# One named table set for logarithm and exponential on ScalarE, in a hybrid decoder step

## The diff under test

A call names ScalarE's set `natural_log_exp_and_others` in five places: after the first Silu, ahead of the logarithms of the q and k norms, ahead of the exponentials that open the mixers, after the sigmoids of the gates, and after the loop over the expert windows. The functions, their operands and their order stay as they are.

```diff
--- before.py
+++ after.py
@@ -53,6 +53,7 @@
 ESLOT = 6
 EXW = 3 * D * FF // P
 EPS = 1e-6
+LN_EXP = "natural_log_exp_and_others"
 NEG = -1.0e30
 
 C_Z, C_A, C_B, C_XBC, C_DT, C_GATE = 1536, 2048, 2052, 2056, 4616, 4632
@@ -549,6 +550,7 @@
             for m in range(KT):
                 pair = ZC[:, 12:28, :].rearrange("p (a m) n -> p m a n", a=2)[:, m]
                 act(pair, pair, ACT.Sigmoid).then_inc(S("gate_read"), 1)
+            nc.scalar.preload_act_table_set(LN_EXP)
             e.wait_ge(S("merged"), KT)
             for k in range(KT):
                 e.wait_ge(S("x2"), k + 1)
```

## The program it belongs to

```python
def _rms_norm(x, w):
    y = xf * lax.rsqrt(jnp.mean(xf * xf, axis=-1, keepdims=True) + EPS)
    return y * w
# q, k: l2norm, again with rsqrt; conv outputs: silu
g = -jnp.exp(lp['dn_A_log']) * jax.nn.softplus(dn_a + lp['dn_dt_bias'])
dt = jax.nn.softplus(ssm_dt + lp['ssm_dt_bias'])
beta = jax.nn.sigmoid(dn_b)
# both mixers, per chunk
cs = jnp.cumsum(gc, axis=-1)
decay = jnp.exp(jnp.where(tri_incl, cs[..., :, None] - cs[..., None, :], -jnp.inf))
# gates, router, experts
merged = jax.nn.sigmoid(gate_dn) * y_dn + jax.nn.sigmoid(gate_ssm) * y_ssm
p_group = jax.nn.softmax(g_logits, axis=-1)
act = jax.nn.silu(gate) * up * w_tok[..., None]
```

## Baseline

| | before |
|---|---|
| median of 3 runs | 901.95 us (899.47 to 902.05) |
| profiled execution, its own time | 901.02 us |
| its span in the trace | 899.3 us |
| granted TensorE clock, mean | 0.935 |
| PE busy | 780.3 us (87%) |
| DVE busy | 263.5 us (29%) |
| ACT busy | 222.0 us (25%), 522 instructions |
| chain that ended last | PE 81%, DVE 7%, ACT 5%, DMA 3%, issue 3% |

### Profiler output for the unedited kernel

One profiled execution on the slowest core, in us unless ns is written; L12 is line 12 of the kernel. 1 busy time (PEld: TensorE's weight loads), 2 busy tenths in 40 slices (PEclk: granted clock), 3 DMA queues, 4 the chain that ended last, 5 costly groups with the idle time before them and its releaser, 6 DMA issues.

```text
span 899.3 us, 21936 instructions
## 1 busy us (share of the span) xinstructions
PE 780.3 (87%) x9281; PEld 558.2 (62%) x9282; DVE 263.5 (29%) x731; ACT 222.0 (25%) x522; POOL 79.3 (9%) x187
## 2 busy tenths in 40 slices
PE   2679999999876689998988997569999999999984
PEld 2577777876664466776766775325556555655643
DVE  0044404411253465645611212431111111111123
ACT  1331131127413421521550003401111111111116
POOL 7000000010113210000000000011111111111100
PEclk9969999999977789999999999758999999999997
DMA  7826779994437754151026087407999975898201
GB/s 247 222 85 213 270 268 331 319 320 147 113 91 187 187 141 141 48 164 48 24 77 240 0 348 300 193 1 264 415 418 408 414 325 209 333 407 329 122 3 52
DMA packets 106471, 189.43 MB, mean 211 GB/s; under 512 B 9276, under 2 KB 70409, under 8 KB 98232
## 3 DMA queue, kind: packets, MB, share of 16 engines
q1 hardware_dynamic: 106424, 188.76, 59.0%
HBM read 180.16 MB, written 8.59 MB: 210 GB/s over the span
## 4 chain that ended last, share of the span: by engine, by line
PE 81%; DVE 7%; ACT 5%; DMA 3%; issue 3%; SPq 1%; POOL 0%; ACTq 0%; DVEq 0%; POOLq 0%
PE ps L1074 16%; PE ps L495 8%; PE ps L1232 7%; PE ps L443 6%; PE ps L461 5%; PE ps L510 4%; PE ps L408 3%; PE ps L1016 3%; PE ps L387 3%; PE ps L464 2%; PE ps L391 2%; PE ps L451 2%; DMA arena<-in_w_ada 1%; ACT arena L1460 1%; PE ps L503 1%
## 5 line engine op out<-in xcount | busy, mean ns | idle before, releaser
L1074 PE MATMUL ps<-arena 128*128 128x288 f32 x576 | 144.9, 412 | 0.0
L1074 PEld LDWEIGHTS ps<-arena 128*128 128x128 f32 x576 | 109.7, 193 | 31.0 <-DMA arena<-in_w_in 0.8
L495 PE MATMUL ps<-arena 128*32 128x128 f32 x2432 | 75.8, 278 | 12.5 <-issue 11.2
L495 PEld LDWEIGHTS ps<-arena 128*32 128x32 f32 x2432 | 66.2, 112 | 28.8 <-issue 27.7
L1232 PE MATMUL ps<-arena 128*128 128x288 f32 x256 | 71.1, 422 | 4.1 <-ACT arena L1583 4.1
L443 PE MATMUL ps<-arena 128*32 128x256 f32 (+1 forms) x936 | 64.4, 388 | 8.1 <-POOL arena L367 8.1
L1232 PEld LDWEIGHTS ps<-arena 128*128 128x128 f32 x256 | 47.1, 194 | 20.4 <-issue 8.8
L721 DVE TENSOR_SCALAR level<-arena 128x288 f32<-128x288 f32 x38 | 16.3, 429 | 114.4 <-PE ps L464 114.4
L443 PEld LDWEIGHTS ps<-arena 128*32 128x32 f32 (+1 forms) x936 | 26.3, 109 | 31.3 <-issue 25.1
L461 PE MATMUL ps<-level,arena 32*128 32x256 f32 x624 | 44.7, 401 | 0.5 <-DVE arena L724 0.5
L365 POOL TENSOR_TENSOR arena<-arena 128x192 f32<-128x192 f32 x39 | 20.5, 526 | 268.0 <-PE ps L443 234.2
(11 more groups left out here) (420 smaller groups left out, 1048.5 us busy)
## 6 DMA issues: line engine op xcount, KB each, us to landing
arena<-in_w_exp_gate SPq DMA_DIRECT2D x32, 1024.0 KB, 7.9
arena<-in_w_exp_up SPq DMA_DIRECT2D x32, 1024.0 KB, 10.0
arena<-in_w_exp_down SPq DMA_DIRECT2D x32, 1024.0 KB, 9.0
arena<-in_w_ada SPq DMA_DIRECT2D x12, 2048.0 KB, 10.2
arena<-in_w_in SPq DMA_DIRECT2D x18, 1024.0 KB, 6.0
arena<-in_w_ada_final SPq DMA_DIRECT2D x4, 2048.0 KB, 14.9
arena<-in_w_in SPq DMA_DIRECT2D x16, 512.0 KB, 4.0
arena<-in_state_ssm_rec SPq DMA_DIRECT2D x8, 512.0 KB, 6.8
```

Source lines behind the costliest of these rows:

```text
L495: l = mm(ps[CW * q:CW * (q + 1), 5, 0:P].rearrange("p (g f) -> p g f", g=2), xwin[:, at:at + CW], gate_up[:, :, k, f:f + HF], start=(k == ...
L1074: l = mm(ps[:, 2 + 2 * sl + m, 0:TOK], w_ring[sl][:, k, m * P:(m + 1) * P], HN[:, k, :], start=(k == 0), stop=(k == KT - 1))
```

## Forecast, written ahead of the run

TensorE was taken to set the end (busy 87% of the span, 81% of the chain). Four norm loads, 5.1 us, and the mixer's 0.2 us gave 5.3 us: 901.95 - 5.3 = 896.6, predicted 896.5 us, range 893.0 to 899.4.

## Measured

Change in run time: -0.49%.

The changed kernel takes 896.26 us (median of 8, 894.28 to 900.61) beside 900.81 us (median of 8, 898.79 to 903.75) for the kernel before: the ratio is 0.9951, 95% interval 0.9931 to 0.9971, so 4.5 us faster. The profiled execution of the changed kernel was the longest of its runs, 900.61 us.

What follows compares the result with a forecast made beforehand.

Steps and rivals of the forecast that it cites:

- That the loads go, and their price: On ScalarE, some 33 table loads of 1.283 us each become about 10, taking some 29 us of its work away.
- First and last norm: One load on the chain in each, at 44.60 and 884.81 us, wholly exposed, 1.28 us each.
- The second norm: Both its loads on the chain, at 556.27 and 558.08 us, wholly exposed, 1.28 us each.
- The mixer: The load at 430.50 us is worth only about 0.2 us, as matmuls and the next decays' exponential end almost as late.
- The granted clock: Could add or take away some; its fall in the norms' idle stretches was expected to stay, perhaps a little shorter.

Runs made afterwards that it cites:

- second set of runs: The changed kernel run again with no edit, beside the kernel before on one chip: 894.68 us, ratio 0.9934 (0.9910 to 0.9959).

## Looking back

### Why the prediction was right, and where one term was too large

The prediction was 896.5 us, from a gain of 5.3 us; 896.26 us was measured, 4.5 us under the kernel before (ratio 0.9951, 0.9931 to 0.9971). That the times agree within 0.3 us is in part luck: the gain was forecast 0.8 us too large, and it was taken off 901.95 us, the median of three runs, where eight runs put the kernel before at 900.81 us. The two errors offset each other.

**The main cause.** The kernel is faster because TensorE no longer waits for table loads in the three norms over all 288 tokens, where it has no other work that lasts as long. Two runs show it from both sides. With the loads put back in these three places (and one more behind the first norm, which cost 0.7 us of its own) the kernel took 901.21 us, ratio 1.0009 to the kernel before (0.9991 to 1.0026), so the gain was gone. With the loads put back at the nine inverse roots of the mixers alone it took 895.07 us, ratio 0.9940 (0.9921 to 0.9959), like the changed kernel with 894.68 us beside it, so 18 of the loads that were taken away were worth little: 0.4 us by these medians, with some 2.8 us of uncertainty. How the gain divides among the three norms rests on the traces alone, as no run put the loads of a single norm back.

**That the loads go, and their price, was right.** About 33 loads before and 10 after were forecast, and the trace has 33 and 10. The trace agrees with the Trainium skill, page "ScalarE: Activation LUTs", section "Table sets: the hidden batching unit", by which a logarithm and an exponential need one load together in the set that has both. Each load took 1.283 us, and with six more of them between logarithm and exponential in each norm the kernel took 22.96 us more, 1.28 us a load. The Trainium skill, same page, section "What ACT_TABLE_LOAD costs", has 1283 ns for the load, as here, and 1380 ns of drain beside it for a switch. Here the load began 0.02 us after the logarithm had ended (44.58 to 44.60) and the exponential 0.01 us after the load: no such time shows where the kernel already waits for the end of the logarithm before it goes on.

**First and last norm, one load of 1.28 us each, was right.** TensorE's pause from the last sum of squares to the next work that needed the norm went from 7.06 to 5.78 us in the first norm (44.06 to 51.12 before, 42.41 to 48.19 after), and from 7.07 to 5.78 us in the last (884.26 to 891.33 before, 885.22 to 891.00 after). The reason given, that TensorE has nothing else to do, holds as it stands for the last norm alone. In the first it had 24 small transposes that waited for a transfer, at 44.61 us in the changed kernel, and behind them it was idle for just 0.83 us (4.56 us before).

**The second norm was mis-sized: 2.57 us forecast, 1.75 us measured.** This is the step that was off. The prediction counted both its loads as wholly exposed, as both stand on the chain that ended last and TensorE was taken to have nothing else to do. The load between the functions was. The load ahead of the logarithm was not: the last two matmuls of the sum of squares ran beside it (556.30 to 557.05, the load 556.27 to 557.55) and ended 0.5 us before it. Once it was gone, these matmuls, 0.77 us, stood in its place on the chain. With the load put back the way from the last square to the logarithm was 1.32 us, without it 0.83 us. So the stretch that was to shrink from some 9 to 6 us, from the last residual block to the router's matmuls, went from 9.63 to 7.88 us. The chain names only what ended last at each step, and the second to last was half a microsecond behind.

**The mixer, about 0.2 us, was right.** There it had been asked what ends next if the load goes: TensorE's matmuls, and behind them the exponential of the next decays. With the load put back the way from the logarithm to VectorE's eight updates was 3.09 us, without it 2.92 us, so it was worth 0.17 us: without it ScalarE waited 1.08 us for TensorE's running sums. What ran beside the load was these matmuls; the exponential is ScalarE's own work and came behind the load. The other loads of the mixers stood nowhere on the chain that ended last.

With the measured terms the sum is 1.28 + 1.75 + 1.28 + 0.17 = 4.5 us, the same as the difference of the first medians. In the second set of runs the changed kernel gained 5.7 us by its medians (ratio 0.9934, 0.9910 to 0.9959), which has the 4.5 us inside its interval. Whether something small adds to the four terms cannot be told from these runs.

**The granted clock** was named as what could add or take away some, and was left out of the sum; the terms of the sum add up to the measured gain without it. That it would still fall in the shorter pauses was right, that it might fall for a little less long does not show: its mean was 0.86 in the 7.06 us pause of the first norm and 0.68 in the 5.78 us that are left, 0.82 and 0.71 in the last norm. Between executions of one kernel it can differ by more than this change is worth. Two executions of the same changed kernel had spans of 898.9 and 892.3 us, with mean clocks of 0.927 and 0.934. The second norm took 7.88 and 7.89 us in them; what differed was stretches of matmuls: from the start of the last prompt tile to the sum of squares in its mixer it was 37.97 us in the long one and 36.41 us in the short, and from the load behind the gates' sigmoids to the last square of the second norm 82.55 us (471.85 to 554.40) and 80.82 us (468.05 to 548.87). These two stretches hold 3.3 of the 6.6 us. Windows of TensorE on the first of them and on a part of the second, behind the load of the delta rule's output weights, begun at the same point of the work within 0.3 us, first in the long execution, then in the short (us, busy (instructions), granted clock, DMA share, GB/s):

```profile
389.00:428.00 39.00, 35.58 (x372) 0.96 0.26 75
473.00:480.00 7.00, 6.80 (x21) 0.76 1.06 403
```

```profile
387.00:426.00 39.00, 35.58 (x387) 1.00 0.25 71
469.00:476.00 7.00, 6.64 (x27) 1.00 1.07 408
```

In the same time the short execution did 15 matmuls more in the first stretch and 6 more in the second, with the clock at 2.4 GHz throughout. In the long one it was at 1.2 GHz for a part of each. The Trainium skill, page "TensorE: Matmul & The Clock Gate", section "Part 1: The HAM clock gate (the "warmup" mystery)", says that the number of matmuls done at the lower level varies from run to run of one kernel; the two traces agree. Read from this one long execution alone (span 898.9 us against 899.3 us before) the change would have seemed worth 0.4 us.

### What to carry to other kernels

Logarithm and exponential in turn on ScalarE cost a table load at each change; one set that holds both takes them away, and what that is worth is up to 1.28 us for each load that TensorE waits for, and little for the others: here 23 loads and 29.3 us of ScalarE gave 4.5 us. Look for the places where a reduction over all tokens ends in such a pair and TensorE waits for it. When a load on the chain is to go, ask at once what ends next without it: a load that was placed ahead of a wait hides what it overlaps, and only the rest is won.

### What the runs showed of the hardware that was not expected

A table load that waits for nothing starts ahead of the semaphore wait of its activation: in the mixer of the kernel before, the load for the logarithm ran from 428.15 to 429.43 us, ScalarE was then idle for 0.69 us until TensorE's sums came, and the logarithm began at 430.12 us. So the load ahead of a pair could run in the wait for its input, while the load between the two functions, of which one needs the result of the other, always lay between them.

Even a load put behind the pair was not free. Between the first norm's exponential and its next work, at 46.93 us, ScalarE waited only 0.60 us for VectorE in the kernel before. With a load of 1.28 us put into this wait, from 46.45 us on, its next work began at 47.75 us, 0.7 us later than it would have.
